# The query latent's root mean square as a per-row scale in the softmax, with the query tiles in another order and on another engine

## The edit

The inverted root of the query latent is no longer multiplied into the query tiles. For the prompt's rows it is computed with rows on the partitions (four columns of `vec`), multiplied by the softmax's scale, and used as a per-partition scale in the exponent and in its bias. For the 64 sample rows it is computed as a 128x64 tile `rqs` and multiplied in when the sample queries `qs` are put together. The plain tiles are copied out of PSUM by ScalarE, which signals a semaphore of their own, `q_free`; `freed(n)` gives the count of `acc_free` without them. The nine tiles run in the order of `QB` (numbers from 6 on are rotary). Heads and tails of the weights of tile m+2 are now made in turn m, for a rotary tile the tail inside the rotary operations. Other uses of `acc_free` change from `m + 1` to `freed(m + 1)`; one of them is shown.

```diff
--- before.py
+++ after.py
@@ -73,6 +73,7 @@
 M_OUT[1] = M_QB + H_MLA + H_MLA // 2
 M_MLP[1] = M_OUT[1] + KD
 M_END = M_MLP[1] + 2 * GROUP * NGROUP
+QB = [0, 6, 1, 2, 7, 3, 8, 4, 5]
 NRAW = 4
 NSPLIT = 2
 LAP = 2 * GROUP
@@ -107,6 +108,16 @@
 A_QM = A_T2 + TILE
 A_FREE = A_QM + 2 * TILE
 SB_END = 229344
+
+
+def plain(n):
+
+    return sum(j < H_MLA for j in QB[0:n])
+
+
+def freed(n):
+
+    return n - plain(max(0, min(n, M_OUT[1]) - M_QB))
 
 
 class Count:
...
@@ -226,7 +237,7 @@
         qs = takeB("qs", [P, 6, NB, HT])
         ropeCb = sb("ropeCb", [P, ROWS], F32, qs0 + 1024)
         ropeSb = sb("ropeSb", [P, ROWS], F32, qs0 + 1024 + TILE)
-        rqn = sb("rqn", [P, ROWS], F32, qs0 + 1024 + 2 * TILE)
+        rqs = sb("rqs", [P, NS], F32, A_SS + 4096)
         rcn = sb("rcn", [P, ROWS], F32, A_MROW)
 
 
...
@@ -433,14 +444,15 @@
 
             load_pages(0)
             wq = t["b_w_qb"][0]
-            for h in range(H_MLA):
-                load(M_QB + h, wcols(wq, (NOPE + ROPE) * h, 3), k=3)
-            for j in range(H_MLA // 2):
-                m = M_QB + H_MLA + j
+            for n, j in enumerate(QB):
+                if j < H_MLA:
+                    load(M_QB + n, wcols(wq, (NOPE + ROPE) * j, 3), k=3)
+                    continue
+                m = M_QB + n
                 sp.wait_ge(wlo_ready, m - NRAW + 1)
-                for n in range(2):
-                    c = (NOPE + ROPE) * (2 * j + n) + NOPE
-                    sp.dma_start(raw[:, m % NRAW, 0:3, 64 * n:64 * n + 64],
+                for a in range(2):
+                    c = (NOPE + ROPE) * (2 * (j - H_MLA) + a) + NOPE
+                    sp.dma_start(raw[:, m % NRAW, 0:3, 64 * a:64 * a + 64],
                                  wq[:, c:c + 64].rearrange("(k p) n -> p k n", p=P)).then_inc(w_loaded[m % NRAW], 16)
 
             sp.wait_ge(acc_ready, M_OUT[1])
...
@@ -560,8 +572,11 @@
                 part = part or range(k)
                 if 0 in part and half != 1:
                     pe.wait_ge(wlo_ready, at(m + 1, i))
-                    if m >= 2 or i is not None:
-                        pe.wait_ge(acc_free, at(m - 1, i))
+                    n_qb = m - 2 - M_QB
+                    if i is None and 0 <= n_qb < len(QB) and QB[n_qb] < H_MLA:
+                        pe.wait_ge(q_free, plain(n_qb + 1))
+                    elif m >= 2 or i is not None:
+                        pe.wait_ge(acc_free, at(freed(m - 1), i))
                 s = m % NSPLIT
                 cols = ((0, 0),) if n != HALF else ((0, 0), (1, HALF)) if half is None else ((half, HALF * half),)
                 for kk in part:
@@ -867,7 +882,10 @@
             for j in range(5):
                 dense(M_BIN + j, tiles(mh), tiles(ml), ready=(mem_lo, lambda kk: 16 + kk + 1) if j == 0 else None)
             pe.wait_ge(std_ready, 5)
-            stats(37)
+            pe.wait_ge(sq_used, 37)
+            for r in range(RT):
+                mm(ps[:, 5, 64 * r:64 * r + 64], ss[:, P * r:P * r + P], ones[:, 0:64], start=True, stop=True)
+            mm(ps[:, 4, 0:NS], ones[:, :], ss[:, SEQ:ROWS], start=True, stop=True).then_inc(ss_ps, 1)
             def qb_tile(n):
                 if n < M_OUT[1] - M_QB:
                     dense(M_QB + n, tiles(xh), tiles(xl), ready=(qa_lo, lambda kk: kk + 1) if n == 0 else None)
...
@@ -918,7 +936,8 @@
                         last = pe.transpose(ps[:, bank, P * c:P * c + P], uk[:, c, n - RT - 1, :], ident[:, :])
                     last.then_inc(uk_tr, 1)
 
-            pe.wait_ge(acc_free, M_OUT[1])
+            pe.wait_ge(acc_free, freed(M_OUT[1]))
+            pe.wait_ge(q_free, H_MLA)
             pe.wait_ge(qr_ready, H_MLA // 2)
             pe.wait_ge(uk_in, 32)
             pe.wait_ge(uv_in, 32)
...
@@ -1284,7 +1303,7 @@
                 if middle:
                     middle(h - 1)
                 if part == 3:
-                    act.wait_ge(acc_free, m + 1)
+                    act.wait_ge(acc_free, freed(m + 1))
                     do(f(t2[:, :], t1[:, :], ACT.Tanh, scale=0.5), C[gate_tanh])
 
             def first_turn(h):
...
@@ -1390,16 +1409,23 @@
                     j = m - M_BIN
                     squares(qa[:, j, :])
                     head(xh[:, j, :], qa[:, j, :], G_BQ + j, C[qa_hi])
-            root(6, Q_LORA, rqn[:, :])
+            act.wait_ge(ss_ps, 6)
+            do(f(rqs[:, :], ps[:, 4, 0:NS], ACT.Sqrt, bias=EPS, scale=1.0 / Q_LORA))
+            do(f(vec[:, 42:42 + RT], ps[:, 5, 0:64 * RT:64], ACT.Sqrt, bias=EPS, scale=1.0 / Q_LORA), C[std_ready])
             def qb_tile(n):
-                if M_QB + n + 1 < M_OUT[1]:
-                    w_head(M_QB + n + 1)
+                m, j = M_QB + n, QB[n]
                 if n == 0:
+                    w_head(m + 1)
                     for c in range(2):
                         act.dma_start(uk[:, c, :, :], t["w_uk"][:, P * c:P * c + P, :].rearrange("h p n -> p h n")).then_inc(uk_in, 16)
                     act.wait_ge(qa_lo, 3)
                     for c in range(2):
                         act.dma_start(uv[:, c, :, :], t["w_uv"][:, P * c:P * c + P, :].rearrange("h p n -> p h n")).then_inc(uv_in, 16)
+                if m + 2 < M_OUT[1]:
+                    w_head(m + 2)
+                if j < H_MLA:
+                    act.wait_ge(acc_ready, m + 1)
+                    do(f(halves(qn[:, j, :]), acc(m), ACT.Copy), C[q_free])
 
             sample_keys(1, 0)
             sample_keys(1, 1)
@@ -1446,8 +1472,9 @@
                              bias=vec[:, v + 4 + b:v + 5 + b], scale=MEM_SCALE, accum_out=vec[:, v + 8 + b:v + 9 + b]),
                            C[u_exp] if b else own)
                 else:
-                    keys = P * ((q - MEM_UNITS) // H_MLA + 1)
-                    do(f(mE[:, q % 2, 0:keys], ps[:, q % 2, 0:keys], ACT.Exp, bias=vec[:, v + 4:v + 5], scale=MLA_SCALE,
+                    i = (q - MEM_UNITS) // H_MLA
+                    keys = P * (i + 1)
+                    do(f(mE[:, q % 2, 0:keys], ps[:, q % 2, 0:keys], ACT.Exp, bias=vec[:, v + 4:v + 5], scale=vec[:, 48 + i:49 + i],
                          accum_out=vec[:, v + 8:v + 9]), C[u_exp])
 
             def unit_turn(q):
...
@@ -1849,13 +1876,18 @@
             out_and_mlp(0, G_KVN)
             invert(4, rstd[:, :])
 
-            def rotary(m, outs, r, signal):
+            def rotary(m, outs, r, signal, between=None):
 
                 dve.wait_ge(acc_ready, m + 1)
                 do(tt(halves(t1[:, :]), acc(m), halves(ropeCb[:, :]), ALU.mult))
+                if between is not None and between < M_OUT[1]:
+                    w_tail(between)
                 for a in range(4):
                     b = 32 * (a ^ 1)
                     do(tt(halves(t2[32 * a:32 * a + 32, :]), acc(m)[b:b + 32], halves(ropeSb[b:b + 32, :]), ALU.mult), C[acc_free] if a == 3 else own)
+                if r is None:
+                    do(tt(outs, t1[:, :], t2[:, :], ALU.add), signal)
+                    return
                 do(tt(t1[:, :], t1[:, :], t2[:, :], ALU.add))
                 for nth, (out, a, b) in enumerate(outs):
                     do(tt(out, t1[a:b, :], r[a:b, :], ALU.mult), signal if nth == len(outs) - 1 else own)
@@ -1891,15 +1923,18 @@
             mem_queries(1)
 
             def qb_tile(n):
-                m = M_QB + n
+                m, j = M_QB + n, QB[n]
                 if n == 0:
-                    invert(6, rqn[:, :])
-                if m + 1 < M_OUT[1]:
                     w_tail(m + 1)
-                if n < H_MLA:
-                    scaled(m, qn[:, n, :], rqn[:, :])
-                elif m < M_OUT[1]:
-                    rotary(m, ((qr[:, n - H_MLA, :], 0, P),), rqn[:, :], C[qr_ready])
+                    invert(6, rqs[:, :])
+                    rows = vec[:, 42:42 + RT]
+                    do(dve.reciprocal(rows, rows))
+                    do(ts(vec[:, 48:48 + RT], rows, MLA_SCALE, None, ALU.mult))
+                    do(ts(vec[:, 52:52 + RT], rows, -MLA_SCALE, None, ALU.mult))
+                if j >= H_MLA:
+                    rotary(m, qr[:, j - H_MLA, :], None, C[qr_ready], m + 2)
+                elif m + 2 < M_OUT[1]:
+                    w_tail(m + 2)
 
             qb_tile(0)
             sample_max(1, 0)
@@ -1936,17 +1971,23 @@
             do(dve.memset(qs[64:P, 2, :, :], 0.0))
             do(dve.memset(qs[0:64, 3, :, :], 0.0))
 
+            def norms(rows, heads):
+
+                size = rows.stop - rows.start
+                return rqs[rows, :].rearrange("p (b t) -> p b t", t=TS).unsqueeze(1).to_broadcast([size, heads, NB, TS])
+
             def rope_queries(half, which):
 
                 for a in range(2):
-                    do(copy(qs[64 * half:64 * half + 64, which, :, :].rearrange("p b (j a t) -> p a j b t", a=2, t=TS)[:, a],
-                            qr[64 * a:64 * a + 64, :, SEQ:ROWS].rearrange("p j (b t) -> p j b t", t=TS)))
```

(21 more changed lines are left out.)

## The program it belongs to

```python
z = rmsnorm(h, w['b_norm1'][bl]) @ w['b_w_in'][bl]
qa, qm = z[..., :Q_LORA], z[..., Q_LORA:]                     # Q_LORA = 384
qh = (rmsnorm(qa, w['b_q_norm'][bl]) @ w['b_w_qb'][bl]).reshape(b, t, H_MLA, NOPE + ROPE)
q_nope = qh[..., :NOPE]                                       # 6 heads x 128
q_rope = rope(qh[..., NOPE:], pos)                            # 6 heads x 64
q_lat = jnp.einsum('bthn,hcn->bthc', q_nope, w['w_uk'])
o_lat = mla_attend(q_lat, q_rope, c, kr, pos)
# in mla_attend, for a block of queries:
s = (jnp.einsum('bqhc,bkc->bhqk', ql, c) + jnp.einsum('bqhr,bkr->bhqk', qr, kr)) * scale
s = jnp.where(mask[None, None], s, -1e30)
p = jax.nn.softmax(s, axis=-1)
```

## Where the time went without the edit

| | us |
| --- | --- |
| median of three runs | 1651.38 (1650.91 to 1653.55) |
| profiled execution | 1651.49 |
| its span | 1649.7 |
| TensorE busy (PE) | 1547.9 (94%) |
| VectorE busy (DVE) | 827.9 (50%) |
| ScalarE busy (ACT) | 565.6 (34%) |
| GpSimd busy (POOL) | 50.4 (3%) |
| the chain that ended last, by engine | PE 72%, DVE 5%, ACT 2% |

### Its profile

How to read it: one execution, slowest core, us unless ns; L and a number is a source line. 1 busy time by engine, 2 the same in 40 slices (tenths; PEclk the granted TensorE clock), 3 DMA queues, 4 the chain that set the end, 5 groups by cost and what they waited for, 6 DMA issues and landing times.

```text
span 1649.7 us, 28864 instructions
## 1 busy us (share of the span) xinstructions
PE 1547.9 (94%) x11443; PEld 1438.9 (87%) x11443; DVE 827.9 (50%) x1288; ACT 565.6 (34%) x876; POOL 50.4 (3%) x76
## 2 busy tenths in 40 slices
PE   3899999779999999999999789999899999999998
PEld 3889999569999999999988457766799999999998
DVE  4846777635533433334576645655454334343344
ACT  4532222323422313223443135555243223132234
POOL 1120000010000000000001000000000000000000
PEclk8999999889999999999999889999999999999999
DMA  6543333122232332222324303543122223323221
GB/s 193 167 141 92 92 92 92 56 82 77 77 90 77 90 88 78 82 83 77 90 80 120 107 11 93 145 121 99 46 83 70 84 81 89 87 76 89 76 89 58
DMA packets 229383, 149.34 MB, mean 91 GB/s; under 512 B 11121, under 2 KB 222466, under 8 KB 229282
## 3 DMA queue, kind: packets, MB, share of 16 engines
q1 hardware_dynamic: 218802, 122.57, 25.8%
q0 software_dynamic: 6032, 20.28, 4.1%
q10 hardware_dynamic: 4448, 5.11, 0.9%
HBM read 140.26 MB, written 7.68 MB: 90 GB/s over the span
## 4 chain that ended last, share of the span: by engine, by line
PE 72%; DVE 5%; ACT 2%; issue 1%; ACTq 0%; DVEq 0%
PE ps L572 57%; PE ps L1064 3%; PE ps L1022 2%; PE ps L1091 2%; PE ps L1005 1%; PE ps L932 1%; PE ps L967 1%; PE ps L968 1%; DVE t L1858 1%; DVE wl L1566 1%; DVE rstd L1585 1%; PE ps L935 1%; PE ps L962 1%; PE ps L1000 0%; ACT wh L1172 0%
## 5 line engine op out<-in xcount | busy, mean ns | idle before, releaser
L572 PE MATMUL ps<-xh,wh 128*128 128x288 f32 x1542 | 334.5, 299 | 15.1 <-DVE wl L1566 15.1
L572 PE MATMUL ps<-mh,wh 128*128 128x288 f32 (+1 forms) x1424 | 325.3, 297 | 17.0 <-DVE wl L1566 13.7
L572 PE MATMUL ps<-xh,wl 128*128 128x288 f32 x1542 | 329.7, 295 | 0.0
L572 PE MATMUL ps<-xl,wh 128*128 128x288 f32 x1542 | 329.5, 295 | 0.0
L572 PE MATMUL ps<-ml,wh 128*128 128x288 f32 (+1 forms) x1424 | 322.9, 296 | 0.0
L572 PE MATMUL ps<-mh,wl 128*128 128x288 f32 (+1 forms) x1424 | 322.8, 295 | 0.0
L1172 ACT ACTIVATE wh<-raw 128x1024 fp32r<-128x1024 f32 (+1 forms) x195 | 202.1, 1036 | 286.0 <-PE ps L572 268.3
L1566 DVE TENSOR_TENSOR wl<-raw,wh 128x1024 fp32r<-128x1024 f32 (+1 forms) x195 | 233.0, 1195 | 74.0 <-ACT wh L1172 72.7
L572 PEld LDWEIGHTS ps<-xh,wh 128*128 128x128 f32 x1542 | 248.3, 190 | 20.6 <-DVE wl L1566 17.3
L572 PEld LDWEIGHTS ps<-mh,wh 128*128 128x128 f32 x1424 | 237.5, 190 | 19.9 <-DVE wl L1566 14.5
L572 PEld LDWEIGHTS ps<-xl,wh 128*128 128x128 f32 x1542 | 248.6, 189 | 0.0
(11 more groups left out here) (290 smaller groups left out, 1341.7 us busy)
## 6 DMA issues: line engine op xcount, KB each, us to landing
raw<-in_w_up SPq DMA_DIRECT2D x64, 512.0 KB, 4.0
raw<-in_w_down SPq DMA_DIRECT2D x64, 512.0 KB, 3.6
pages<-in_cache_mla SPq DMA_DIRECT2D x128, 160.0 KB, 2.2
raw<-in_a_w_in SPq DMA_DIRECT2D x26, 512.0 KB, 3.8
memkc<-in_cache_mem_k POOLq DMA_DIRECT2D x16, 256.0 KB, 4.6
memvc<-in_cache_mem_v POOLq DMA_DIRECT2D x16, 256.0 KB, 5.7
raw<-in_a_w_out SPq DMA_DIRECT2D x8, 512.0 KB, 3.7
raw<-in_b_w_out SPq DMA_DIRECT2D x8, 512.0 KB, 3.7
```

The source lines that it names most:

```text
L572: last = mm(ps[:, 2 * (m % 2) + c, 0:n], w[:, s, kk, :], x(kk, col, n), start=(kk == 0 and nth == 0), stop=(kk == k - 1 and nth == 2))
```

## On the chip

Run time stayed within half a per cent, down by 0.29%.

The changed kernel took 1647.96 us (median of 7 runs, 1646.24 to 1648.79), the one before beside it 1651.75 us. The ratio is 0.9971, with a 95% interval of 0.9959 to 0.9982. The forecast was 1641 us with a range of 1637 to 1646. The profiled execution took 1647.94 us.

What follows compares the result with a forecast made beforehand. The prediction took VectorE to set the end of the query stretch, with TensorE the limit after the change, though not reached. It summed 1651.4 - 8 - 2.5 + 0.3 = 1641.2 us, 8 times in 10 between 1637 and 1646.

Steps and rivals of the forecast that it cites:

- VectorE is busy almost throughout the stretch, and the rotary tiles at its end leave TensorE idle: From latent tiles' end to first key and value transpose (881.4 to 930.8 us), VectorE sets the end; TensorE waits 5.82 us last.
- alone from 912.1 us on: At the stretch's end, three successive rotary tiles, each with four operations of 3.12 us together, leave only VectorE working.
- TensorE's own work in the stretch: Same stretch: about 36 us, the limit once rotary tiles are spread with tails inside them, though not reached.
- 10.2 us of VectorE's work are taken away: Query stretch: six evictions and three products of 0.76 us each, and most of a 3.75 us reciprocal, off VectorE's 49 us.
- ScalarE gets six copies of about 0.7 us, and has room: Query stretch: ScalarE takes over the six evictions from VectorE, about 0.7 us each, and has room for them.
- these ordered waits: ScalarE waits for a tile's end before memory exponent and key copies; if this cancels the gain and clock stays low, 1655 us.
- Up to the fourth tile nothing is gained, then 8 us: Query stretch, followed tile by tile: gain comes only at the end, first transpose at about 923 us, 8 us earlier.
- 2.5 us from a higher clock in the key and value stage: TensorE's clock, 0.64 of full in 920 to 932 us, mostly recovers with TensorE busy up to the stage: 2.5 us gained.
- Nothing changes elsewhere: Rest of the kernel: the sum holds only 8 and 2.5 us gained and 0.3 us against, no term ahead of the stretch.
- 0.3 us against for the sample queries' products: Sample queries: products with the broadcast scale replace copies of the same size; 0.3 us counted against.

Runs made afterwards that it cites:

- the scale alone: Against the changed kernel: old tile order, VectorE evicting plain tiles, weight heads and tails one tile ahead; 1651.38 us, ratio 0.9997 to the kernel before.
- The second profile of the changed kernel: From a repeat of the changed kernel with nothing edited, beside the kernel before again; median 1648.39 us, ratio 0.9975.

## Looking back

### Why the prediction had the direction right and the size wrong

The main cause of the gain is the order of the tiles: rotary tiles between plain ones let TensorE work while VectorE turns them. With the old order put back in the changed kernel, TensorE's waits that end with VectorE grew from 3.7 to 10.6 us, the stretch of the query tiles from 44.8 to 51.9 us, and the kernel took 1656.96 us, 0.27% more than before the change. The main cause of the shortfall that the runs settle is ScalarE's queue: four loads issued there stood ahead of the key copies. Issued one turn later, the stretch was 40.8 us and the kernel took 1643.35 us, a ratio of 0.9947 where the change had 0.9971.

The prediction took 8 us off the stretch and 2.5 us off the clock of the stage behind it, and added 0.3 us. In the two profiles 4.6 us and 1.2 us came, 0.1 us in the rest, and 2.3 us were lost ahead of the stretch.

- **VectorE is busy almost throughout the stretch, and the rotary tiles at its end leave TensorE idle: right for the end, wrong for the rest.** VectorE was busy for 35.8 of the 49.35 us before, and for only 3.6 of the 10 us from 890 to 900. It set the pace at the start, by the reciprocal, and at the end, by the rotary tiles. Even there it did not work alone from 912.1 us on: TensorE was busy for 6.8 of the last 18.7 us. TensorE's own work in the stretch was put at 36 us, and its busy time was 33.0. With the change its waits fell from 16.3 to 10.4 us, the last of them from 5.8 to 2.5 us. In that last wait VectorE itself had stood for 3.5 us until ScalarE's copies came, behind the eviction of the last plain tile. VectorE's load then no longer set the pace: with its six evictions given back to it, the stretch was 43.7 us, 1.1 us shorter, where a stretch set by VectorE would have grown by 3 to 4.5.
- **10.2 us of VectorE's work are taken away: right in size, but little of it is time.** By the lengths of the instructions it was 10.0 us, as the reciprocal measured 553 ns where 0.4 us was estimated, and three short operations on four columns put 0.5 us back. VectorE's busy time in the stretch fell from 35.8 to 26.4 us. With the root mean square moved alone, in the old order, the stretch was 1.7 us shorter, and the kernel took as long as before (ratio 0.9997, 0.9987 to 1.0006).
- **"ScalarE gets six copies of about 0.7 us, and has room": the step that failed in kind.** The copies measured 0.65 us, and by busy share ScalarE had room. But it takes its instructions in order, and a copy that waits for a tile's end, or stands behind an issue, delays the next key copy and the exponent. The prediction names these ordered waits, but lets them cost no more than the gain of the first tiles. In the old order, ScalarE's evictions with heads two tiles ahead made the stretch 4.2 us longer than the scale alone (51.9 for 47.7 us), and 3.2 us of that are waits that end with ScalarE.
- **Up to the fourth tile nothing is gained, then 8 us: the second half came at 7.5 us, and the first lost 2.9, so 4.6 us were left.** The fourth tile started 16.7 us into the stretch before (898.09 us) and 19.6 us after (903.32 us); from there to the end of the stretch it was 32.67 us before and 25.14 after. The third tile had still been 1.2 us ahead (12.0 for 13.2 us). Two things lie between the starts of the third and the fourth: the key copies behind the issues, with the half clock after them, and the exponent. The prediction names the ordered waits of ScalarE for both, but not the issues nor this half clock. The third tile itself took 4.1 us for 2.7, at 0.50 of TensorE's clock (1.2 GHz) from 895.7 to 899.1 us after the wait for the key copies, and the exponent, now behind that tile's head and eviction on ScalarE, made TensorE wait 2.4 us. The four issues held ScalarE before the change too (to 890.3 us), but there the key copies still came in time, as TensorE stood until 889.5 us for VectorE. With the four loads issued a turn later, the third tile ran at full clock, the fourth started 15.6 us into the stretch, and the stretch was 4.0 us shorter, at 40.8 us: the 8 us that were forecast and 0.6 more. With the exponent put ahead of the head and eviction as well, its wait was 1.0 us, but 0.5 us came back as waits for rotary operations (stretch 40.2 us).
- **2.5 us from a higher clock in the key and value stage: 1.2 us.** The 13.5 us at half clock from 923.4 us shrank to some 3.4 us from 929.8 us and did not vanish. Why is open. TensorE still waited 2.5 us just ahead of the stage, but in the kernel with the loads later and the exponent first it waited as long and kept its full clock from 925 to 950 us. Where VectorE evicted the plain tiles it waited 2.1 us and kept it too. In these two kernels that part was 1.9 and 2.3 us shorter still.
- **Nothing changes elsewhere: 2.3 us were lost ahead of the stretch.** In the first profile 0.75 us of it is there when the reciprocal ahead of layer 0's MLP starts (421.56 for 420.81 us), after products of 296 ns instead of 292; the rest comes with some 3.4 us at half clock from 431.5 us. The second profile of the changed kernel has the slower products and the half clock too, the one profile of before has neither. Of the seven profiles of kernels with the change's instructions up to there, six have the slower products and reached the stretch at 882.3 to 884.4 us. The seventh, of the kernel with only the loads issued later, has neither and reached it at 881.4 us. The medians show a gain of 3.8 and, in the second comparison, 3.2 us, less than the 5.8 us from the stretch on, which fits a loss that most executions have. Whether the change makes this likelier, or executions scatter so, stays open.
- **0.3 us against for the sample queries' products: right** (four at 352 for 285 ns).

These are the slower products ahead of the stretch, by groups from 386 to 418 us, before and then after, and the windows of 430 to 435 us in the two, with the granted clock third from the end:

```profile
L572 PE MATMUL ps<-mh,wh 128*128 128x288 f32 x68 | 14.3, 292 | 0.0
```

```profile
L587 PE MATMUL ps<-mh,wh 128*128 128x288 f32 x68 | 14.6, 296 | 0.0
```

```profile
430.00:435.00 5.00, 5.00 (x40) 5.00 (x39) 2.35 (x3) 2.43 (x3) 0.00 (x0) 1.00 0.36 107
```

```profile
430.00:435.00 5.00, 4.73 (x24) 4.73 (x25) 2.96 (x4) 2.42 (x3) 0.00 (x0) 0.66 0.39 107
```

ScalarE's load of its function table ahead of the exponent took 1.28 us, with TensorE waiting behind it. The Trainium skill, page "ScalarE: Activation LUTs", section "What ACT_TABLE_LOAD costs", gives 1283 ns, and the trace agrees; its further 1380 ns of drain for a switch are not seen here, as the copy ahead ended at 901.20, the load started at 901.22 and the exponent at 902.51 us.

### What to carry to other kernels

An engine with a low busy share has no room if its queue is in order and work that another engine waits for stands behind something slow: look at the instruction that ends each wait, and at what its engine did in the microseconds before. Spread a tile that is costly to evict between cheap ones before thinning its eviction; here the order was worth 7.1 us of the stretch with ScalarE evicting, 4.0 us together with earlier heads and tails where VectorE did, and the thinner arithmetic in the old order 1.7. The kernel that these runs point to, VectorE evicting the plain tiles and the loads issued later, was not run. Count the issues of transfers as work of the issuing engine, and price a wait of TensorE of a few microseconds with the half-clock work that may follow.

### What the hardware showed that was not expected

- Issuing four loads kept ScalarE's queue for 4.0 us (888.15 to 892.1), and 2.7 us when they were issued later (1.00 and 1.71 us). The Trainium skill, page "DMA: Bandwidth & Descriptors", section "Issuing engines are not separate DMA queues", calls the sequencer's time for issuing "usually small relative to the DMA itself". Here the issues of the pairs took 1.00 and 2.90 us, and their transfers had landed after a median of 5.8 and 9.4 us, so they were the smaller part, but long enough to hold up TensorE; moving them was worth 4.0 us of the stretch.
- The granted clock fell to half after a wait of 2.4 us in both profiles of the changed kernel (from 895.7 and 894.5 us); with that wait gone, the clock stayed full to the end of the stretch. The kernel before had waits of up to 2.65 us up to there, and full clock up to 923 us. With the loads later, TensorE also waited 2.4 us for the exponent (to 896.8 us), and the clock stayed full behind it. The length of a wait alone didn't tell.
- The reciprocal of 64 columns took 553 ns, 0.147 of the 3754 ns for 576 columns, where the ratio of widths is 0.111.
